# Moving five activation regions in on-chip memory by 256 to 448 bytes against the weight tiles

## What was changed

Every constant behind `O_LO` is raised: O_XT by 256 bytes, O_V by 384, O_W, O_ACC, O_H, O_ADA and O_S by 448. The tiles within a region keep their distances to its start. `raw`, `whi` and `wlo` stay where they are.

```diff
 KB = 1024
 BASE = 16512
 O_RAW, O_HI, O_LO = BASE, BASE + 32 * KB, BASE + 48 * KB
-O_XT = BASE + 64 * KB
-O_V = BASE + 98 * KB
-O_W = BASE + 130 * KB
-O_ACC = BASE + 164 * KB
-O_H = BASE + 180 * KB
-O_ADA = BASE + 196 * KB
-O_S = BASE + 204 * KB
+O_XT = BASE + 64 * KB + 256
+O_V = BASE + 98 * KB + 384
+O_W = BASE + 130 * KB + 448
+O_ACC = BASE + 164 * KB + 448
+O_H = BASE + 180 * KB + 448
+O_ADA = BASE + 196 * KB + 448
+O_S = BASE + 204 * KB + 448
```

## What the kernel has to compute

```python
# first block: chunked MLP mixing, then a gated FFN with a convolution over tokens
m_l = silu(c) @ ada_w + ada_b                       # shifts, scales, gates
z = gelu(h @ w_in); u, v = split(z); v = rmsnorm(v, g_v)
h = h + m2 * ((u * (w_s @ v + b_s)) @ w_out)        # w_in 2048 x 8192, w_out 4096 x 2048
z = dwconv(h @ w_up, conv_w, conv_b); g, v = split(z)
h = h + m5 * ((silu(g) * v) @ w_down)               # w_up 2048 x 11264, w_down 5632 x 2048
# second block: 16 meta tokens in front (272 tokens), two attention layers
q, k, v, gate = split(h @ w_a)                      # 2048 x 8192, differential attention
h = h + (rms_norm(o) * silu(gate)) @ w_ao
k, v = split(rms_norm(h) @ w_kv); q, gate = split(rms_norm(h) @ w_b)
h = h + (o * silu(gate)) @ w_bo                     # sliding window with sinks
out = rms_norm(h)[16:]
```

## Where the time went without the edit

| what | value |
|---|---|
| time, median of 3 runs (lowest, highest) | 2307.07 us (2306.97, 2310.62) |
| the profiled execution: span | 2307.5 us |
| PE matmul busy | 2269.1 us, 98% |
| PE weight load busy | 1987.6 us, 86% |
| VectorE busy | 1567.9 us, 68% |
| ScalarE busy | 1135.0 us, 49% |
| chain that ended last: PE, DVE, DMA | 93%, 3%, 2% |
| of it L1873 (tok_unit), L1920 (chan_unit), L1934 and L1936 (up_unit) | 37%, 22%, 14% and 7% |
| device memory traffic | 213 GB/s over the span |

### Its profile

How to read it: one execution, slowest core, us unless ns; L and a number is a source line. 1 busy time by engine, 2 the same in 40 slices (tenths; PEclk the granted TensorE clock), 3 DMA queues, 4 the chain that set the end, 5 groups by cost and what they waited for, 6 DMA issues and landing times.

```text
span 2307.5 us, 34559 instructions
## 1 busy us (share of the span) xinstructions
PE 2269.1 (98%) x13313; PEld 1987.6 (86%) x13313; DVE 1567.9 (68%) x2108; ACT 1135.0 (49%) x1700; POOL 102.8 (4%) x202
## 2 busy tenths in 40 slices
PE   5999999999999999999999999999999999999998
PEld 5888888888888888888888889999999999878987
DVE  6878777777888865666656776566566645655655
ACT  3355444444465543555445554544444444565544
POOL 0010100011100000000000001000000000100000
PEclk8999999999999999999999999999999999999999
DMA  9999788798867755555655555444444544544453
GB/s 368 386 385 392 238 283 265 240 338 315 311 220 259 252 199 189 183 192 182 199 170 196 195 190 166 160 151 141 135 153 140 163 154 161 168 134 124 136 184 127
DMA packets 230041, 493.05 MB, mean 214 GB/s; under 512 B 9682, under 2 KB 12520, under 8 KB 226824
## 3 DMA queue, kind: packets, MB, share of 16 engines
q1 hardware_dynamic: 210384, 432.05, 55.0%
q0 software_dynamic: 14272, 50.99, 6.7%
q10 hardware_dynamic: 5256, 8.20, 1.1%
HBM read 488.49 MB, written 2.10 MB: 213 GB/s over the span
## 4 chain that ended last, share of the span: by engine, by line
PE 93%; DVE 3%; DMA 2%; SPq 1%; issue 0%; ACT 0%; DVEq 0%
PE ps L1873 37%; PE ps L1920 22%; PE ps L1934 14%; PE ps L1936 7%; PE ps L2415 4%; DMA mods<-in_ada_w 2%; DVE acc L1195 2%; SPq L416 1%; PE ps L2238 1%; PE ps L2400 1%; PE ps L2257 1%; PE ps L2046 1%; PE ps L2384 1%; PE ps L1901 0%; PE ps L2371 0%; PE ps L2387 0%
## 5 line engine op out<-in xcount | busy, mean ns | idle before, releaser
L1127 DVE TENSOR_TENSOR wlo<-raw,whi 128x1024 fp32r<-128x1024 f32 x720 | 872.5, 1222 | 502.1 <-ACT whi L582 500.4
L582 ACT ACTIVATE whi<-raw 128x1024 fp32r<-128x1024 f32 x720 | 756.7, 1057 | 818.0 <-PE ps L1873 399.3
L1934 PE MATMUL ps<-xt__59,whi 128*128 128x512 f32 x1408 | 495.0, 397 | 1.2 <-DVE h L1345 0.7
L1936 PE MATMUL ps<-xt__59,wlo 128*128 128x256 f32 x1408 | 394.4, 280 | 0.0
L1873 PE MATMUL ps<-whi,xt__59 128*128 128x512 f32 x1024 | 328.8, 397 | 3.7 <-DVE xt__59 L1264 3.7
L1920 PE MATMUL ps<-xmh__60,whi 128*128 128x272 f32 x1088 | 323.1, 297 | 0.6 <-DVE h L1345 0.3
L1934 PEld LDWEIGHTS ps<-xt__59,whi 128*128 128x128 f32 x1408 | 264.5, 188 | 66.3 <-DVE h L1345 2.2
L1920 PE MATMUL ps<-xmh__60,wlo 128*128 128x272 f32 x1088 | 315.2, 290 | 0.0
L1920 PE MATMUL ps<-xml__61,whi 128*128 128x272 f32 x1088 | 313.3, 288 | 0.0
L1936 PEld LDWEIGHTS ps<-xt__59,wlo 128*128 128x128 f32 x1408 | 265.9, 189 | 0.1
L1873 PEld LDWEIGHTS ps<-whi,xt__59 128*128 128x128 f32 x1024 | 194.4, 190 | 44.2 <-issue 4.2
(11 more groups left out here) (338 smaller groups left out, 3258.0 us busy)
## 6 DMA issues: line engine op xcount, KB each, us to landing
raw<-in_a_w_in SPq DMA_DIRECT2D x128, 1024.0 KB, 5.3
raw<-in_ffn_w_up SPq DMA_DIRECT2D x88, 1024.0 KB, 5.1
ada<-in_ada_w POOLq DMA_DIRECT2D x96, 512.0 KB, 4.4
raw<-in_a_w_out SPq DMA_DIRECT2D x48, 1024.0 KB, 6.0
raw<-in_ffn_w_down SPq DMA_DIRECT2D x44, 1024.0 KB, 5.1
mods<-in_ada_w SPq DMA_DIRECT2D x64, 512.0 KB, 11.0
raw<-in_b_w_in SPq DMA_DIRECT2D x32, 1024.0 KB, 5.4
ada<-in_ada_w SPq DMA_DIRECT2D x16, 1024.0 KB, 9.2
```

What stands on the lines that cost most here:

```text
L582: act.activation(whi[:, r % 4], raw[:, r // 2, r % 2], ACT.Copy).then_inc(hi_ready, 1)
L1127: dve.tensor_tensor(wlo[:, r % 4], raw[:, r // 2, r % 2], whi[:, r % 4].bitcast(F32), ALU.subtract).then_inc(lo_ready, 1)
L1934: pe.matmul(both, whi[:, r % 4, i, c * P:c * P + P], xt_[:, :, k * T:k * T + T], start=first and i == 0, stop=last and i == 1, skip_group_ ...
L1936: return pe.matmul(ps[:, bank + c, 0:T], wlo[:, r % 4, i, c * P:c * P + P], xth[:, k, :], start=False, stop=last and i == 1, skip_group_ch ...
```

## Measured

The edit hardly moved the run time (+0.23%).

The time rose from 2310.07 us (median of 11 runs of the kernel before, taken beside the others) to 2315.71 us (11 runs). The ratio is 1.0023, with a 95% interval of 1.0015 to 1.0031: slower by about 5.3 us.

What follows compares the result with a forecast made beforehand. The prediction took TensorE, busy 98% of the span, as the bound. Gains of 4 us in the up projections and about 1 us at L1873, with no wait moving, made 2302 us; its range was 2282 to 2318 us.

Steps and rivals of the forecast that it cites:

- only the pace of TensorE or a new wait could move the end: Whole span: TensorE is busy 98% of it and carries 93% of the chain that ended last; only these could matter.
- If the two operand reads of TensorE ... meet less often at other addresses, part of that comes back: Up projections: 30 to 40 ns of each of 1408 pairs are not columns, 42 to 56 us, of which part returns.
- The sum, 4 us from the up projections (3 ns for each of 1408 pairs) and 1 us from L1873: Up projections and token-major units (L1873, 37% of the chain): gains of 4 us and about 1 us, making 2302 us.
- the units of 272 columns don't care, because they meet all places: Units stepping their operand 1088 bytes per k, 22% of the chain: all eight places occur per chunk, average unchanged.
- No wait moves, since VectorE and ScalarE have idle time: Waits across the kernel: none changes, so they add nothing to the forecast sum.
- The way to the other side: Up projections: pairs take 0.36 us throughout, adding 7 us, and as much at L1873, 2321 us; slower by over 0.2%: 0.21.

## Review

### Why the prediction was wrong

The prediction had 2302 us, 5 us below the 2307.07 us that it started from; measured was a loss of 5.3 us. Its range, 2282 to 2318 us, holds the 2315.71 us, but not for the reasons given: two effects that it did not foresee cancel in part, which is luck. Without the smaller one the time would have been about 2320 us, outside the range.

The main cause of the measured outcome is that moving the O_V region by 384 bytes against the weights puts its activation tiles, the stationary operand of the token-major matmuls, at 128 modulo 256 from the weights that TensorE streams meanwhile. Each of the 1056 matmuls of the down projections then starts 232 instead of 227 ns after the one before, together 5.2 us, and the 768 matmuls of the mixing's output lose 4.5 us. Moving O_V alone by 384 bytes gave the whole loss (ratio 1.0022, 1.0012 to 1.0031). Putting it alone back, with all other regions as in the change, left no loss that the timing shows (1.0006, 0.9995 to 1.0017), though the sums of that trace still hold 3.6 us, at stages with tiles 448 bytes off. Moving the weights along with everything left no matmul of these stages slower. About two fifths of the loss are hidden by a gain of 4.2 us in the first 140 us, where DMA is the limit and what it fills in O_V (`mods4`, one of the five slots for `ada_w`) starts at a multiple of 256 bytes after the change.

- **That only the pace of TensorE or a new wait could move the end**: right for 10.4 us of loss. The gain of 4.2 us came as shorter waits, which the prediction ruled out.
- **"If the two operand reads of TensorE ... meet less often at other addresses, part of that comes back"**: this is the step that failed, in its sign. The kernel before had all regions at the same place modulo 512, and the prediction took that for the bad case that a move would relieve. It is the best case that any run showed: 227 ns at a distance of 0 and at 256, 232 ns at 128 and 384, and mixed values at 448, where the last projection lost 0.7 us. The prediction had read no row that told which side of the effect the old place was on. The matmuls of tok_unit on `xmh_` and `xml_`, whose place steps by 64 bytes, were a hint: their distances were 231 to 233 ns in the medians, in the same trace in which those on `hth` took 227.
- **The sum, 4 us from the up projections (3 ns for each of 1408 pairs) and 1 us from L1873, both sizes given without a working**: the up projections gained nothing (496.3 against 496.2 us). Their activations, at 256, are the streamed operand there, and no run put them at another distance than 0 or 256. L1873 was mis-sized and of the wrong sign: it lost 10.4 us instead of gaining 1.
- **That the units of 272 columns don't care, because they meet all places**: right. `oth` and `otl` moved by 448 and changed by 0.4 us in 97.
- **"No wait moves, since VectorE and ScalarE have idle time"**: wrong. The start waits for the DMA queues, which were full (DMA share 1.05 from 60 to 120 us), and the destinations in O_V, now at multiples of 256 bytes, cut the mean 2 KB packet from 88.8 to 87.5 ns. TensorE's wait there for the sums in `acc`, which need what DMA brings, fell from 5.4 to 3.5 us.
- **The way to the other side, in which the new places meet worse, each kind of unit loses 7 us and the time is 2321 us**: right in kind for L1873, wrong for the up projections, and too large because the gain of the start was not seen. The loss alone, without that gain, would have been 2320 us (2310 and 10.4), an estimate from these sums; no kernel isolated it.

The waits of TensorE up to 145 us, first before and then after, show the part of the start:

```profile
PE ps L1977 <- DVE acc L1195: 5.4, 3, 2.2
PE ps L1873 <- DVE xt__59 L1264: 3.7, 2, 3.1
...
PE ps L1965 <- DMA mods<-in_ada_w: 1.2, 1, 1.2
```

```profile
PE ps L1977 <- DVE acc L1195: 3.5, 3, 1.6
PE ps L1873 <- DVE xt__59 L1264: 3.2, 2, 2.9
...
PE ps L1965 <- DMA mods<-in_ada_w: 0.4, 1, 0.4
```

These waits fell by 3.2 us. The rest of the 4.2 us is not isolated; the granted clock has a part in it, at 0.86 from 120 to 145 us before and 1.00 after, but 0.97 and 0.91 from 60 to 120 us.

Open is what inside TensorE the distance acts on. The load of the next stationary tile begins 3 ns after the start of each matmul of tok_unit (median, in both traces), so a meeting of that load with the stream is the likely place, but a rule that asks only for the distance of the next tile doesn't fit all groups. With O_V alone moved by 384 bytes, matmuls of `wlo` slowed from 227 to 232 ns while they loaded `usl`, which had not moved. And among the matmuls on `xmh_` and `xml_`, those whose own and next tile both lay at 0 modulo 256 still took 228 to 233 ns in the medians. That the tiles that follow each other lie at different distances seems to cost too; no run isolates it.

### What to carry to other kernels

Where TensorE is the limit and each matmul loads a new stationary operand, keep all stationary tiles and the streamed tile at the same place modulo 256 bytes; here the other distances tried cost 2 to 6 ns on average per matmul of 512 columns. Where the DMA queues are full, place everything that DMA fills at a multiple of 256 bytes and shift all regions together: moving the whole layout by 128 or by 384 bytes, so that both hold, took this kernel to 2305.33 and 2305.84 us, 0.24% and 0.26% below before. When one change moves two effects, compare the traces stage by stage: the net here, 5.3 us, hid a loss twice as large.

### What the runs showed of the hardware

- TensorE's load of the stationary operand and its stream of the moving operand do not look independent. With VectorE, ScalarE, GpSimd and DMA all idle, the distance between matmuls of 512 columns on `hth` and `htl` was 227.1 ns on average (11 of them) where these tiles were at the same place modulo 256 as the weights, and 232.8 ns (21) where they were 128 apart; only TensorE was reading then. The Trainium skill, page "SBUF — State Buffer", section "Who interferes with whom", gives TensorE two independent read ports and says that only the port pair shared by VectorE and GpSimd causes contention; the measurement does not fit two reads that leave each other alone. That it is these two reads that meet is argued from the idle engines, and not isolated.
- In the stage with full queues a 2 KB packet took 84.2 ns on average with all destinations at multiples of 256 bytes, and 88.8 ns with all at 128 modulo 256, 5.4% more; the rates were 407 and 386 GB/s. The Trainium skill, page "DMA: Bandwidth & Descriptors", section "How a descriptor splits into AXI transactions", says that a transaction must start at a 256-byte boundary, so that a transfer which does not start there begins with one that fetches unused bytes. By an estimate from that section a 2 KB packet that starts 128 bytes off needs nine transactions instead of eight. It tells this of reads; the trace agrees in direction for writes into on-chip memory, with 5.4% more time. In the stretch from 300 to 400 us, where the share is lower, 82% of the 2 KB packets took 84 ns both before and with everything at multiples of 256, so the cost showed in the stage with full queues and not there.
- The up projections took 492.9 to 499.5 us in the profiled executions, whether O_XT lay at 0 or at 256 from the weights (before 496.3; O_V by 384, 499.5; the change with O_V back, 492.9). This scatter of a few us between executions is not explained, and it is nearly as large as the net effect; only the sums by stage and the repeated timing told them apart from it.
